# A two-layer transformer step: the tiles after a seam multiply x before it is divided by its root

### What does this kernel compute?

```python
def rmsnorm(x, g):
    xf = x.astype(jnp.float32)
    y = xf * lax.rsqrt(jnp.mean(xf * xf, axis=-1, keepdims=True) + EPS)
    return (y * g.astype(jnp.float32)).astype(x.dtype)

def modulate(x, shift, scale):
    return x * (1 + scale) + shift

def swiglu(x, w_in, w_out):
    a, b = jnp.split(x @ w_in, 2, axis=-1)
    return (jax.nn.silu(a) * b) @ w_out
...
mods = (jax.nn.silu(c) @ ada_w[l] + ada_b[l]).reshape(B, N_ADA, 1, D_MODEL)
shift, scale, gate = mods[:, 0::3], mods[:, 1::3], mods[:, 2::3]
n = modulate(rmsnorm(x, norm_g[l, 0]), shift[:, 0], scale[:, 0])
x = x + 0.5 * gate[:, 0] * swiglu(n, ffn_w_in[l, 0], ffn_w_out[l, 0])
n = modulate(rmsnorm(x, norm_g[l, 1]), shift[:, 1], scale[:, 1])
qa, kva, ga, qb, fb, ib, gb, ma, mb = jnp.split(n @ w_in[l], splits, axis=-1)
...
x = x + gate[:, 1] * (merged @ w_out[l])
n = modulate(rmsnorm(x, norm_g[l, 2]), shift[:, 2], scale[:, 2])
x = x + 0.5 * gate[:, 2] * swiglu(n, ffn_w_in[l, 1], ffn_w_out[l, 1])
```

### What does the change do?

Five seams change: both from a feed-forward stage to the projections, both from the merge to a feed-forward stage, and the one between the layers. Stages around a seam now share one block. In the tail of the stage before, each chunk of x is multiplied by its scale, not by the root, and split in hi and lo (`yhi`, `ylo`); 12 further columns hold the shifts, so a half has 278 columns. The next stage's first four tiles multiply these; the matmuls of mean and spread stand inside the first of the four. VectorE then multiplies the four results by `rs` and adds the shifts' columns. The norm is still formed, for the fifth tile on, and the splits of the coming weight tiles stand among its steps. In the set-up the first unit's copy stands ahead of the squares, the root after the third unit, and the bias matmuls after the first unit's columns. In attention a tile's scores are turned before the values of the tile before, into another bank, and ScalarE's outputs follow the copy. The buffers on the right side of memory are laid out anew for this.

```diff
+SHIFTS = 12
+T2 = T + SHIFTS
+WIDE = T2 // 2
+BATCH = 6
...
+def scaled_scalar(act, s, x, c, mods, w, ts, yhi):
+    act.activation(yhi[:, c, 0:SEQ], x[:, c, 0:SEQ], ACT.Copy, scale=mods[:, 3 * w + 1, c, 0:1]).then_inc(s.yh_done, 1)
+    if c in (BATCH - 1, DC - 1):
+        c0, n = (0, 1) if c < DC - 1 else (BATCH, 2)
+        act.wait_ge(s.yx_done, n)
+        act.activation(yhi[:, c0:c + 1, SEQ:T], ts[:, c0:c + 1, :], ACT.Copy).then_inc(s.ys_done, 1)
+
+def scaled_vector(dve, s, x, c, mods, w, ts, yhi, ylo):
+    if c in (BATCH - 1, DC - 1):
+        c0, n = (0, 1) if c < DC - 1 else (BATCH, 2)
+        dve.wait_ge(s.ys_done, n)
+        dve.tensor_tensor(ylo[:, c0:c + 1, SEQ:T], ts[:, c0:c + 1, :], yhi[:, c0:c + 1, SEQ:T].bitcast(F32),
+                          ALU.subtract).then_inc(s.yl_done, 1)
+    dve.wait_ge(s.yh_done, c + 2)
+    dve.scalar_tensor_tensor(ylo[:, c, 0:SEQ], x[:, c, 0:SEQ], mods[:, 3 * w + 1, c, 0:1], yhi[:, c, 0:SEQ].bitcast(F32),
+                             ALU.mult, ALU.subtract).then_inc(s.yl_done, 1)
+
+def seam_product(pe, wt, where, out, yhi, ylo, seam, root, ssq, st, rt, mean, ident):
+    u, slot = where
+    pe.wait_ge(wt.lo_done, 2 * u + (slot + 3))
+    for c in range(DC):
+        pe.wait_ge(seam.yl_done, seam.landed(c))
+        mm = wt.some(pe, slot, out, yhi, ylo, DC, c, c + 1, cols=WIDE)
+        if c == DC - 1:
+            mm.then_inc(wt.mm_done, 1)
+        if c == 4:
+            mean_tensor(pe, root, ssq, st, mean)
+        if c == 6:
+            spread_tensor(pe, root, st, rt, ident)
+
+def unscale(dve, done, count, psum, rs, out):
+    b = T - WIDE
+    dve.tensor_tensor(out[:, 0:WIDE], psum[:, 0, 0:WIDE], rs[:, 0:WIDE], ALU.mult)
+    dve.tensor_tensor(out[:, WIDE:T], psum[:, 1, 0:b], rs[:, WIDE:T], ALU.mult).then_inc(done, 1)
+    dve.wait_ge(done, count)
+    dve.tensor_tensor(strided(out[:, SEQ:T], [NI, NB], [1, NI]), strided(out[:, SEQ:T], [NI, NB], [1, NI]),
+                      strided(psum[:, 1, b + 1:b + NSEQ], [1, NB], [0, NI]), ALU.add).then_inc(done, 1)
...
# set-up: ScalarE
-                for c in range(DC):
-                    square(act, root, x, c, sq)
                 for n in range(len(early)):
...
                     ada_copy(act, ada, pt[0][:, 0, :], md, n)
-                    if n == 1:
+                    if n == 0:
+                        for c in range(DC):
+                            square(act, root, x, c, sq)
+                    if n == 2:
                         root_scalar(act, root, pr, rt5, rs, eps, idle)
# set-up: TensorE
-                unit(0)
-                unit(1)
-                pe.wait_ge(rev_ev, 2)
-                root_tensor(pe, root, ssq, pr, rt5, mean, ident)
+                columns(0)
                 pe.wait_ge(la_done, 5)
...
-                unit(2)
-                unit(3)
+                turned(0)
+                columns(1)
+                turned(1)
+                columns(2)
+                turned(2)
+                pe.wait_ge(rev_ev, 2)
+                root_tensor(pe, root, ssq, pr, rt5, mean, ident)
+                columns(3)
+                turned(3)
# feed-forward: VectorE, the start
+                    def between(c):
+                        if c in (-1, 2):
+                            wt.split_lo(dve, wt.at(3 + c // 3), DC)
+                        if c == 5:
+                            first(0)
+                            wt.split_lo(dve, wt.at(4), DC)
+                    def first(q):
+                        wt.multiplied(dve, wt.at(2 * q))
+                        dve.tensor_copy(sh[:, q, 0:1], pa[q][:, 1, T - WIDE:T - WIDE + 1])
+                        unscale(dve, un_done, 4 * q + 1, pa[q], rs, us[:, 0, :])
+                    def second(q):
+                        dve.tensor_copy(sh[:, q, 1:2], pg[q][:, 1, T - WIDE:T - WIDE + 1])
+                        unscale(dve, un_done, 4 * q + 3, pg[q], rs, us[:, 1, :])
+                        dve.wait_ge(un_done, 4 * q + 4)
+                        dve.scalar_tensor_tensor(g32[:, q, 0:SEQ], us[:, 1, 0:SEQ], sh[:, q, 1:2], sa[:, q, 0:SEQ], ALU.add, ALU.mult)
+                        dve.tensor_tensor(g32[:, q, SEQ:T], us[:, 1, SEQ:T], sa[:, q, SEQ:T], ALU.mult).then_inc(prod_done, 1)
...
-                    norm_vector(dve, s, x, rs, tmp, ts, mods, w3, nhi, nlo)
+                    if came:
+                        root_vector(dve, came_root, pg[1], rt5, rs, came.rv_done)
+                        dve.wait_ge(came.rv_done, 1)
+                        dve.wait_ge(came.ra_done, 1)
+                    norm_vector(dve, s, x, rs, tmp, ts, mods, w3, nhi, nlo, between if came else None)
# feed-forward: TensorE, the start (the fifth tile's pair waits for prod_done as before)
+                        if came and j0 + j == 2 and q == 0:
+                            wt.each(pe, wt.at(ti + 2 * q, j), pa[q], nhi, nlo, DC, s.nl_done)
...
-                    wt.first_products(pe, 0, (pa[0], pg[0]), nhi, nlo, DC, s.nl_done)
-                    pair(0, 0, 0, 1, 0)
+                    if came:
+                        seam_product(pe, wt, wt.at(0), pa[0], yhi, ylo, came, came_root, ssq, pg[1], rt5, mean, ident)
+                        wt.product(pe, wt.at(1), pg[0], yhi, ylo, DC, cols=WIDE)
+                        pe.wait_ge(came.ra_done, 1)
+                        pe.wait_ge(came.rv_done, 1)
+                        if units:
+                            ada_columns(pe, ada, pg[1][:, 0, ADA0:], ada_raw, 0)
+                        wt.product(pe, wt.at(2), pa[1], yhi, ylo, DC, cols=WIDE)
+                        if units:
+                            pe.wait_ge(ada.md_done, 1)
+                        wt.product(pe, wt.at(3), pg[1], yhi, ylo, DC, cols=WIDE)
+                    else:
+                        wt.first_products(pe, 0, (pa[0], pg[0]), nhi, nlo, DC, s.nl_done)
+                        pair(0, 0, 0, 1, 0)
# projections: TensorE
-                    wt.first_products(pe, 0, pp, nhi, nlo, DC, s.nl_done)
-                    for t in range(2, NT):
-                        pe.wait_ge(ev_done, t - 1)
-                        wt.product(pe, wt.at(t), pp[t % 2], nhi, nlo, DC)
+                    seam_product(pe, wt, wt.at(0), pp[0], yhi, ylo, came, came_root, ssq, com.pg[1], rt5, mean, ident)
+                    for t in range(1, NY):
+                        if t == NY - 1:
+                            pe.wait_ge(came.ra_done, 1)
+                            pe.wait_ge(came.rv_done, 1)
+                        wt.product(pe, wt.at(t), pp[t], yhi, ylo, DC, cols=WIDE)
+                    for t in range(NY, NT):
+                        pe.wait_ge(un_done, 2 * (t - NY) + 2)
+                        wt.each(pe, wt.at(t), pp[t % 4], nhi, nlo, DC, s.nl_done)
# feed-forward and merge: VectorE, the tail (merge alike)
                             residual(dve, pa[c % 2], c, 3 * w3 + 2, rt[:, c % 2, :], x_done, res_done, DC * c0 + c + 1)
+                            if seam and c in (BATCH - 1, DC - 1):
+                                dve.wait_ge(res_done, DC * c0 + c + 3)
+                                scaled_samples(dve, seam, x, mods, nxt, ts, 0 if c < DC - 1 else BATCH, c + 1)
                             if c >= 1:
                                 add_square(dve, root, c - 1, sq, ssq)
...
+                            if seam and c >= 1:
+                                scaled_vector(dve, seam, x, c - 1, mods, nxt, ts, yhi, ylo)
                         add_square(dve, root, DC - 1, sq, ssq)
+                        if seam:
+                            scaled_vector(dve, seam, x, DC - 1, mods, nxt, ts, yhi, ylo)
# attention: TensorE
                         half_tile(u)
+                        turn(u)
                         if u >= 1:
                             values(u - 1)
-                        turn(u)
```

More of the change, by code:

```diff
@@ L151, with clear @@
 resting = []
+def clear(nc, sems, ctx):
+    for run in runs([s.num for s in sems]):
+        nc.sync.sem_clear(run)
+    while resting:
+        resting.pop().close()
+    resting.append(ctx)
 @contextmanager
@@ L159, in stage, with __init__, sems, close @@
     yield sems
[L160 to L164, removed]
+    clear(nc, sems, ctx)
+class Group:
+    def __init__(self, nc):
+        self.nc, self.ctx, self.held = nc, ExitStack(), []
+        self.block = self.ctx.enter_context(nc.Block(no_gpsimd_drain=True))
+        self.names = ExitStack()
+    def sems(self, *names):
+        found = [self.names.enter_context(self.nc.semaphore(f"{n}_{self.nc.next_id()}")) for n in names]
+        self.held += found
+        return found
+    def close(self):
+        self.ctx.close()
+        clear(self.nc, self.held, self.names)
 class Weights:
@@ L229, in some, with product @@
                 for half in range(2):
-                    mm = pe.matmul(out[:, half, 0:HALF], w[slot][:, k0 + n, :], x[:, n, half * HALF:(half + 1) * HALF],
```

(149 more changed lines are left out.)

197 lines of the change are left out of this document (132 added, 65 removed).

### Where does the old version spend its time?

The page is one execution under the profiler, slowest core; times in us unless marked ns, Lnnn a source line. Parts: engine busy times, 40 slices in busy tenths (PEclk is TensorE's granted clock), DMA queues, the critical chain, the costliest instruction groups (busy, mean ns, idle before and its releaser), DMA issues. The chain is left out here.

```text
span 3194.9 us, 58208 instructions
## 1 busy us (share of the span) xinstructions
PE 2981.6 (93%) x24863; PEld 2837.1 (89%) x24863; DVE 1343.2 (42%) x2775; ACT 966.9 (30%) x1593; POOL 55.4 (2%) x32
## 2 busy tenths in 40 slices
PE   6999998999789999999999999888996999899998
PEld 5999997788579999999989999887874999899998
DVE  4232334356364544333343333543653635433334
ACT  3222222344252333222232222332443314322222
POOL 0000000000030000000000000000000200000000
PEclk8999998999889899999999999999997999899999
DMA  8645225432452427223255522273216325233232
GB/s 277 228 139 179 86 80 155 121 100 61 99 147 71 144 82 236 81 87 92 80 186 197 161 84 86 80 190 105 80 40 168 95 71 156 66 89 91 86 89 73
DMA packets 525540, 378.77 MB, mean 119 GB/s; under 512 B 43780, under 2 KB 470682, under 8 KB 524004
## 3 DMA queue, kind: packets, MB, share of 16 engines
q1 hardware_dynamic: 494346, 307.24, 33.8%
q10 hardware_dynamic: 30938, 67.85, 5.9%
HBM read 344.25 MB, written 39.07 MB: 120 GB/s over the span
## 5 line engine op out<-in xcount | busy, mean ns | idle before, releaser
L218 DVE TENSOR_TENSOR w_lo<-w_raw,w_hi 128x1024 fp32r<-128x1024 f32 (+1 forms) x390 | 483.4, 1240 | 1100.8 <-ACT w_hi L213 1100.6
L213 ACT ACTIVATE w_hi<-w_raw 128x1024 fp32r<-128x1024 f32 (+1 forms) x390 | 405.7, 1041 | 1315.6 <-PE pa L230 680.6
L230 PE MATMUL pa<-nhi,w_hi 128*128 128x272 f32 x1408 | 297.4, 293 | 20.9 <-DVE nlo L273 19.1
L230 PE MATMUL pa<-nhi,w_lo 128*128 128x272 f32 x1408 | 293.3, 290 | 0.0
L230 PE MATMUL pa<-ghi,w_hi 128*128 128x272 f32 x1408 | 291.5, 288 | 1.6 <-DVE glo L832 1.6
L230 PE MATMUL pa<-nlo,w_hi 128*128 128x272 f32 x1408 | 292.8, 290 | 0.0
L230 PE MATMUL pg<-nhi,w_hi 128*128 128x272 f32 x1408 | 292.5, 289 | 0.0
L230 PE MATMUL pg<-nhi,w_lo 128*128 128x272 f32 x1408 | 292.4, 289 | 0.0
L230 PE MATMUL pg<-nlo,w_hi 128*128 128x272 f32 x1408 | 291.8, 289 | 0.0
L230 PE MATMUL pa<-ghi,w_lo 128*128 128x272 f32 x1408 | 291.2, 288 | 0.0
L230 PE MATMUL pa<-glo,w_hi 128*128 128x272 f32 x1408 | 290.3, 288 | 0.0
(11 more groups left out here) (350 smaller groups left out, 4548.3 us busy)
## 6 DMA issues: line engine op xcount, KB each, us to landing
w_raw<-in_ffn_w_in SPq DMA_DIRECT2D x352, 192.0 KB, 2.8
ada_raw<-in_ada_w ACTq DMA_DIRECT2D x26, 2048.0 KB, 9.9
w_raw<-in_w_in SPq DMA_DIRECT2D x156, 192.0 KB, 3.0
w_raw<-in_ffn_w_out SPq DMA_DIRECT2D x128, 192.0 KB, 2.7
w_raw<-in_ffn_w_in SPq DMA_DIRECT2D x176, 128.0 KB, 2.9
ada_raw<-in_ada_w SPq DMA_DIRECT2D x10, 2048.0 KB, 11.7
w_raw<-in_ffn_w_out SPq DMA_DIRECT2D x160, 128.0 KB, 2.4
w_raw<-in_w_in SPq DMA_DIRECT2D x94, 128.0 KB, 3.2
```

The source lines that it names most:

```text
L213: act.activation(self.hi[slot][:, 0:k, :], self.raw[slot][:, 0:k, :], ACT.Copy).then_inc(self.hi_done, 1)
L218: dve.tensor_tensor(self.lo[slot][:, 0:k, :], self.raw[slot][:, 0:k, :], self.hi[slot][:, 0:k, :].bitcast(F32), ALU.subtract).then_inc(sel ...
L230: mm = pe.matmul(out[:, half, 0:HALF], w[slot][:, k0 + n, :], x[:, n, half * HALF:(half + 1) * HALF], start=(n == 0 and w is self.hi and x ...
```

### How fast was the old version?

| | before |
|---|---|
| time, median of 3 runs | 3188.51 us (3187.7 to 3200.23) |
| profiled execution | 3196.55 us, span 3194.9 us |
| TensorE matmul, busy | 2981.6 us (93%) |
| TensorE weight load, busy | 2837.1 us (89%) |
| VectorE, busy | 1343.2 us (42%) |
| ScalarE, busy | 966.9 us (30%) |
| GpSimd, busy | 55.4 us (2%) |
| granted TensorE clock, mean | 0.957 |

### What was expected?

The prediction took TensorE to bound the kernel nearly everywhere, so only its idle or slowed time could be won back; 36 us at seams, about 4 in set-up and 2 in attention made 42 us, giving 3146 us, range 3122 to 3168.

### What happened to the run time?

Faster: a run takes 1.5% less time than it did.

The changed kernel takes 3144.7 us, median of 4 runs (3138.55 to 3152.85), beside 3193.66 us for the kernel before in runs taken with it. The ratio is 0.9848, 95% interval 0.9814 to 0.9882: 49 us or 1.5% faster. The forecast was 3146 us. The profiled executions have spans of 3135.8 us after and 3194.9 us before; they lie 59 us apart, 10 more than the medians, so differences read from these two profiles add up to more than 49 us.

A forecast was written before the change was run, and what follows sets the result against it.

The forecast's parts named there:

- The sum of 42 us: Whole kernel: predicted gain, from 36 us at the five seams, about 4 us in the set-up and some 2 us in attention.
- A seam before loses 14 us (12 idle, 2 by the clock): At each of five seams: TensorE idles 12.0 us and restarts slowly, an estimated 2 us more; five lose 70 us.
- The root's groups between products and six more columns cost about 3.5 us: At each changed seam: root's groups between products cost about 3 us at full clock, six more columns per half about 0.5.
- A projection seam gives 9 us: At each of the two seams before the projections: about 9 us gained.
- In a feed-forward stage the fifth tile waits 4 to 5 us for VectorE, 6 us gained at each of three: Three feed-forward seams: fifth tile awaits norm and first unscaling's second half, TensorE idles 4 to 5 us; about 6 gained each.
- The set-up gives 4 us: First stage: TensorE's 10.28 us wait for a copy behind the squares shrinks; transfers and later chain bound gain to about 4.
- Attention's order gives 2 us: Attention: the new order is worth some 2 us.

### Why was the prediction right, and where it was not?

The time came out as forecast, 3144.7 us measured and 3146 predicted, in part by luck: the forecast took 42 us off 3188.5, and the measured gain is 49 us off 3193.7, since the kernel before ran 5 us slower beside the changed one. The main cause is that TensorE's idle and slowed time at five seams is gone where nothing else waits: with the seams changed alone, and set-up and attention as before, the kernel took 3155.5 us beside 3195.2, and the seams' stretches were 33.4 us shorter together. With the whole change but a meeting of the engines put back at each seam it took 3180.6 us, with five waits of 28.9 us in all at the meetings. The sum of 42 us had 36 for the seams, 4 for the set-up and 2 for attention; in the profiles these gave 33.3, 3.6 and 10.1 us, and within the seams wrong parts cancelled.

- **A seam before loses 14 us (12 idle, 2 by the clock).** Right at the first seam: 12.05 us lay between the products, and the first tile behind took 8.14 us, 2.2 more than the 5.98 of a tile at full clock. TensorE is now busy all of 24 us there at a granted clock of 1.00, where it was busy 16.24 us at 0.72. But a stage behind a seam lost more than that: in the projections the third tile waited 2.37 us for VectorE, and in a feed-forward stage the first two tiles took 15.7 us (2768.50 to 2784.23 in the last one), where two at full clock take 12.
- **The root's groups between products and six more columns cost about 3.5 us.** Right: the four undivided tiles take 27.1 us, 3.2 more than four tiles of 5.98.
- **A projection seam gives 9 us.** Right in the net, 9.5 and 10.7 us, but not for the forecast's reason (its terms, 14 less 3.5, make 10.5, and it names nothing for the rest): the seam with the projections became shorter by 12.1 and 14.1 us, and the meeting behind the projections takes 2.6 and 3.5 back. TensorE reaches it earlier, and in layer 0 VectorE's last copies stand behind the split of a weight tile whose transfer lands only then (at 534 us, TensorE's last product ending at 530.92).
- **In a feed-forward stage the fifth tile waits 4 to 5 us for VectorE, 6 us gained at each of three.** This step failed: TensorE did not wait where and for what the forecast said. The fifth tile waits for nothing: VectorE's norm steps and unscaling are over in time (in the last feed-forward stage TensorE is busy 49.96 of the 50 us that hold the four undivided tiles and the fifth), and this stage, without modulation units, gained 15.2 us, two and a half times the term. The two stages with units became 3.0 us longer and 0.9 us shorter: there TensorE idled 6.82 us each before the fourth tile, for a copy on ScalarE that stood behind a weight split, which itself waited for TensorE's third tile, and 3.76 and 1.87 us for the first unit's transfer. With that copy, and the transfer order behind it, moved ahead of the split, the kernel took 3125.4 us, 19.3 below the changed one, and the two first parts were 12.2 and 5.8 us shorter. Three times 6 is 18 us and the measured sum is 13.1: that a wrong mechanism came within 5 us of the amount is luck.
- **The set-up gives 4 us.** Right: 3.6 us, and 4.8 with the orders of set-up and attention changed alone.
- **Attention's order gives 2 us.** Too small: 6.2 and 3.8 us in the changed kernel, 5.8 and 4.2 with the orders changed alone. The forecast gave no working for this term. TensorE showed as busy for 129.90 of 130 us in this stage before, so idle time gave no sign of the gain; but measured by the step from one group of turned scores to the next, eight such steps took 46.20 us before and 44.77 after, at a clock of 1.00 both times. A busy share of 1.00 left room for 3%.
- **What the sum did not hold:** 7.3 us in the two sample stages, which the change doesn't touch. In six profiled kernels this stage takes from 55.4 to 63.3 us with VectorE's work the same to 0.02 us, and its length largely goes with the granted clock. In layer 0 the gain is within the scatter: with the meeting put back, and nothing of that stage changed, it took 63.25 us, beside 55.37 in the changed kernel and 59.00 before. In layer 1 the four profiled kernels with the new order of attention took 57.9 to 58.5 us and the two with the old one 62.1 and 60.2, so that a part of this gain follows the order of the stage ahead is neither shown nor excluded.

The windows view of that stage of layer 0 in the changed kernel, and in the one with the meeting put back (stretch, length, busy time of TensorE, its weight load, VectorE, ScalarE, GpSimd, then the granted clock, share and GB/s of the transfers), shows the scatter:

```profile
806.99:862.36 55.37, 35.11 (x297) 20.39 (x297) 16.89 (x61) 9.77 (x23) 0.00 (x0) 0.91 0.52 133
```

```profile
813.40:876.65 63.25, 41.27 (x296) 23.92 (x297) 16.89 (x61) 9.76 (x23) 0.00 (x0) 0.78 0.50 117
```

VectorE's 16.89 us are the same and the clock is 0.91 or 0.78. The Trainium skill, page "TensorE: Matmul & The Clock Gate", section "What's actually happening", says that the array's clock has two states, 1.2 and 2.4 GHz, and that the number of matmuls run at the lower one at a kernel's start varies from run to run of one kernel. The traces here show a stage in the middle of two kernels, with the lengths and clocks above; that the same rule makes its scatter is not shown.

Not settled: what shortened the rest of the kernel, outside the seams, set-up, attention and sample stages, by 4.3 us in all; whether a part of the sample stages' gain belongs to attention's order; and how much of what the two stages with units still lose is the first unit's transfer.

### What carries over to other kernels?

Where a stage starts with a scale that is known only after a reduction, multiply the undivided input first and scale the result. Here that paid only with no meeting of the engines between the stages: with one put back at each seam, 36 of 49 us were lost again. After such a move, follow each in-order engine's list once through the new overlap: an order that waits for the bottleneck's next tile must not stand ahead of one that the bottleneck itself waits for (moving one copy, with the transfer order behind it, was worth 19.3 us). And compare stages by steps between repeated events, since an engine that shows as fully busy can still have slack between its starts: attention's steps became 3% shorter at a busy share of 1.00.

### What did the runs show of the hardware that was not expected?

A shorter wait was followed by a longer slow stretch. In the changed kernel TensorE fell to the lower clock after an idle time of 3.76 us, in the second feed-forward stage (granted clock 0.50 from 1184 to 1186 us), and a unit's 64 matmuls took 2.71 us. In the kernel with the copy moved it went on at the full clock there after 1.53 us (1.00), and the same 64 took 1.96; but in the third feed-forward stage they took 3.61 us after an idle time of 2.43. Timeline and windows of that (columns as above; 0.50 is 1.2 GHz):

```profile
1599.22 3.61 PE L587 MATMUL pg<-ada_raw,cp 128*32 128x128 f32 x64 [2.43 <-DMA ada_raw<-in_ada_w]
```

```profile
1600.00:1602.00 2.00, 2.00 (x45) 2.00 (x40) 2.00 (x4) 0.72 (x1) 0.00 (x0) 0.50 1.05 376
```

A wait can thus cost more than its length, and here the length alone did not tell how much more. In the second feed-forward stage the first part became 12.2 us shorter with the copy moved, of which 9.05 are idle time: 6.82 us for the copy, and 3.76 less 1.53 for the transfer. In the third it became 5.8 us shorter: the 6.82 us went, but the wait for the transfer grew from 1.87 to 2.43 us and the 64 matmuls behind it from 1.95 to 3.61.
